# One split place more, one raw place fewer, and one copy moved from VectorE to ScalarE

## The diff under test

The ring of raw units has eight places in place of nine, and the two rings of split parts have five in place of four; `AHEAD` follows and is four in place of three. Every split that is written with `SLOTS` or `AHEAD` is thus that of the next unit. The copy of the transposed probabilities of the own keys goes from VectorE to ScalarE, behind its sister copy, and the semaphore `pt_dve` goes.

```diff
-RAW = 9
-SLOTS = 4
+RAW = 8
+SLOTS = 5
 AHEAD = SLOTS - 1
...
-        pt_dve = sem("pt_dve")
...
             def attended():
                 pe.wait_ge(pt_act, 1)
-                pe.wait_ge(pt_dve, 1)
...
                 if u == 0:
-                    pe.wait_ge(pt_dve, 1)
                     pe.wait_ge(gated_lo, 1)
...
-            weight_hi(2)
-            weight_hi(3)
+            for n in range(2, SLOTS):
+                weight_hi(n)
...
             act.wait_ge(pt_done, 1)
-            nc.scalar.activation(p_t[:, 0, :], bank[:, PT_OLD, :], ACT.Copy).then_inc(pt_act, 1)
+            nc.scalar.activation(p_t[:, 0, :], bank[:, PT_OLD, :], ACT.Copy)
+            nc.scalar.activation(p_t[0:OWN_P, 1, :], bank[0:OWN_P, PT_OWN, :], ACT.Copy).then_inc(pt_act, 1)
...
-            weight_lo(2)
-            weight_lo(3)
+            for n in range(2, SLOTS):
+                weight_lo(n)
...
             weight_lo(U_WI + 6 + AHEAD)
-            dve.wait_ge(pt_done, 1)
-            nc.vector.tensor_copy(p_t[0:OWN_P, 1, :], bank[0:OWN_P, PT_OWN, :]).then_inc(pt_dve, 1)
             weight_lo(U_BG + AHEAD)
```

## The computation

```python
def trunk_layer(x, attend, conv_prev, w_in_l, conv_w_l, w_out_l, wg_l, wu_l, wd_l, g_l, b_l):
    x = layer_norm(DN_ALPHA * x + 0.5 * swiglu(x, wg_l[0], wu_l[0], wd_l[0]), g_l[0], b_l[0])
    y, ks, vs, cs = token_mixer(x, attend, conv_prev, w_in_l, conv_w_l, w_out_l)
    x = layer_norm(DN_ALPHA * x + y, g_l[1], b_l[1])
    x = layer_norm(DN_ALPHA * x + 0.5 * swiglu(x, wg_l[1], wu_l[1], wd_l[1]), g_l[2], b_l[2])
    return x, ks, vs, cs

def token_mixer(x, attend, conv_prev, w_in_l, conv_w_l, w_out_l):
    q, k, v, bg, cg, h = project(x, w_in_l)
    a, k_state, v_state = attend(q, k, v)
    c, conv_state = short_conv(cg * h, conv_prev, conv_w_l)
    y = jnp.concatenate([a, bg * c], axis=-1) @ w_out_l
    return y, k_state, v_state, conv_state
```

## Where the time went without the edit

| what | value |
|---|---|
| median of 3 runs | 327.74 us |
| the profiled execution's own time | 327.76 us |
| its span, slowest core (all cores) | 326.0 us (324.7 to 326.0) |
| TensorE matmul busy | 310.0 us (95%) |
| VectorE busy | 256.0 us (79%) |
| ScalarE busy | 217.5 us (67%) |
| low parts of weights on VectorE, 154 halves | 183.6 us, 1225 ns each |
| high parts of weights on ScalarE, 154 halves | 156.0 us, 1051 ns each |
| DMA | 86.48 MB, mean 265 GB/s |

### One profiled run, no edit

One profiled execution on the slowest core, in us unless ns is written; L12 is line 12 of the kernel. 1 busy time (PEld: TensorE's weight loads), 2 busy tenths in 40 slices (PEclk: granted clock), 3 DMA queues, 4 the chain that ended last, 5 costly groups with the idle time before them and its releaser, 6 DMA issues.

```text
span 326.0 us, 5406 instructions; the slowest of 8 cores (324.7 to 326.0 us)
## 1 busy us (share of the span) xinstructions
PE 310.0 (95%) x2161; PEld 287.7 (88%) x2161; DVE 256.0 (79%) x336; ACT 217.5 (67%) x330; POOL 7.6 (2%) x18
## 2 busy tenths in 40 slices
PE   5899999999999999999999989999999999999990
PEld 5799999999999999999999878679888898888860
DVE  2759898677778864875788899889999878889824
ACT  3668867556655664556567997859987767777720
POOL 0000000000002000010120000000000000000000
PEclk9599999999999999999999999999999999999997
DMA  7999999999529999998611969994999999996001
GB/s 165 339 336 337 339 310 310 338 337 283 190 70 326 323 331 348 321 336 319 212 74 51 329 188 326 311 334 144 319 335 346 338 326 343 346 336 235 31 0 34
DMA packets 16209, 86.48 MB, mean 265 GB/s; under 512 B 2596, under 2 KB 5100, under 8 KB 6260
## 3 DMA queue, kind: packets, MB, share of 16 engines
q1 hardware_dynamic: 16184, 86.14, 79.4%
HBM read 84.98 MB, written 1.15 MB: 264 GB/s over the span
## 4 chain that ended last, share of the span: by engine, by line
PE 82%; DVE 7%; ACT 5%; DMA 2%; issue 2%; SPq 1%; POOL 0%; ACTq 0%; DVEq 0%
PE banks L514 32%; PE banks L516 14%; PE banks L520 11%; PE banks L521 10%; PE banks L522 10%; ACT w_hi L848 3%; DVE w_lo L1135 3%; DMA x_res<-in_x_t 2%; PE banks L605 1%; DVE z_rows L1485 0%; DVE z_rows L1480 0%; ACT L960 0%; PE banks L716 0%; PE banks L802 0%; PE banks L739 0%
## 5 line engine op out<-in xcount | busy, mean ns | idle before, releaser
L1135 DVE TENSOR_TENSOR w_lo<-w_raw,w_hi 128x1024 fp32r<-128x1024 f32 x154 | 183.6, 1225 | 29.9 <-ACT w_hi L848 28.9
L848 ACT ACTIVATE w_hi<-w_raw 128x1024 fp32r<-128x1024 f32 x154 | 156.0, 1051 | 33.5 <-PE banks L516 17.5
L514 PE MATMUL banks<-x_split,w_hi 128*128 128x392 f32 (+1 forms) x368 | 110.2, 370 | 3.7 <-DVE x_split L1191 3.3
L516 PE MATMUL banks<-x_split,w_lo 128*128 128x196 f32 (+1 forms) x368 | 93.9, 255 | 0.0
L514 PEld LDWEIGHTS banks<-x_split,w_hi 128*128 128x128 f32 x368 | 70.4, 191 | 4.9 <-DVE x_split L1191 3.9
L516 PEld LDWEIGHTS banks<-x_split,w_lo 128*128 128x128 f32 x368 | 71.6, 195 | 0.0
L520 PE MATMUL banks<-w_hi,x_hi 128*68 128x256 f32 (+1 forms) x240 | 67.8, 282 | 1.8 <-DVE w_lo L1135 1.6
L522 PE MATMUL banks<-w_hi,x_lo 128*68 128x256 f32 (+1 forms) x240 | 67.3, 280 | 0.0
L521 PE MATMUL banks<-w_lo,x_hi 128*68 128x256 f32 (+1 forms) x240 | 67.2, 280 | 0.0
L514 PE MATMUL banks<-h_hl,w_hi 128*128 128x392 f32 x176 | 51.4, 364 | 0.0
L516 PE MATMUL banks<-h_hl,w_lo 128*128 128x196 f32 x176 | 44.5, 253 | 0.0
(11 more groups left out here) (183 smaller groups left out, 242.4 us busy)
## 6 DMA issues: line engine op xcount, KB each, us to landing
w_raw<-in_weights SPq DMA_DIRECT2D x77, 1024.0 KB, 14.2
w_raw<-in_weights SPq DMA_DIRECT2D x8, 256.0 KB, 7.6
x_res<-in_x_t SPq DMA_DIRECT2D x4, 196.0 KB, 6.2
norm_rows<-in_last_norm SPq DMA_DIRECT2D x1, 544.0 KB
bias_dram<-bias_row SPq DMA_DIRECT2D x1, 512.0 KB
bias<-bias_dram SPq DMA_DIRECT2D x4, 96.0 KB
out_y<-z_rows SPq DMA_DIRECT2D x2, 136.0 KB
out_u<-u_sb SPq DMA_DIRECT2D x1, 144.0 KB
```

Source lines behind the costliest of these rows:

```text
L514: nc.tensor.matmul(out[:, 0:2 * w], part(w_hi, n, at), both, start=start, stop=False)
L516: return nc.tensor.matmul(out[:, 0:w], part(w_lo, n, at), hi, start=False, stop=stop)
L848: nc.scalar.activation(w_hi[:, n % SLOTS, at], raw(n)[:, at], ACT.Copy).then_inc(hi_ready, 1)
L1135: nc.vector.tensor_tensor(w_lo[:, n % SLOTS, at], raw(n)[:, at], w_hi[:, n % SLOTS, at].bitcast(F32), ALU.subtract).then_inc(lo_dve, 1)
```

## A guess before measuring

TensorE was taken to bound the kernel, busy 310.0 of 326.0 us. The only term, 0.6 us from the copy leaving VectorE's stream, gave 327.7 - 0.6 = 327.1 us; predicted 327.0 us, between 326.0 and 328.1 us.

## On the chip

New time over old: 1.0047, so close to no change.

The changed kernel takes 331.01 us (median of 22 runs, 327.7 to 364.36) beside 328.22 us for the kernel before (22 runs, 327.61 to 329.03). The ratio is 1.0047, with a 95% interval of 1.0027 to 1.0067: slower.

What follows compares the result with a forecast made beforehand.

Steps and rivals of the forecast that it cites:

- The mixer: Token mixer, where VectorE splits weights and does the attention's arithmetic in one stream: 0.6 us gained at the end.
- the wait of 1.6 us near 192 us: TensorE's wait of 1.61 us for a low part should go, that part being made one call earlier, by about 188.2 us.
- VectorE's stream up to the gated convolution: From 195.72 us to mix_lo at 204.86 us, with hardly a gap; one unit more of splits does not shorten it.
- the copy that leaves this stream: Mixer: a copy of 0.67 us leaves VectorE, so its next split moves from 200.86 to 200.26 us, 0.6 us.
- the number of units held is the same, and every split is merely one unit further on: Rings: nine raw and four split before, eight and five after; a load still waits for a slot freed at the same moment.
- the first gate part: At the start, ScalarE's copy at 22.93 us comes about 3 us later, at no cost: TensorE needs it two pair units later.
- The slower side: ScalarE waits in order for raw units asked for sooner, delaying silu and parts; PE loses about a microsecond net: 328.8 us; chance 0.12.

## Looking back

### Why the prediction was wrong

The prediction was 327.0 us (326.0 to 328.1), with 0.55 for no change and 0.12 for slower; measured were 331.01 us beside 328.22 us. The change gives the ring of raw units eight places in place of nine, the split parts five in place of four, and one copy to ScalarE. The main cause of the slowdown: in some executions of some cores a weight unit (unit 12, the first behind the six small constant loads) lands late, ScalarE waits for it in program order, and this now delays a small table, `bias_row`, that TensorE must have before unit 11. Where ScalarE waited 7.91 us, TensorE stood still for 5.90 us. With the table's product and TensorE's wait for it taken out, and all else of the change kept, the kernel took 327.64 us beside 328.54 us for the kernel before, and 10 of 10 runs were under 330 us, where 12 of 21 had been over it. The same cut in the kernel before brought 0.65 us, about the product's own 0.61 us, so 0.25 of the 0.90 us stand to the change; what the cut cured is the late executions. The path itself was read in one late execution, in two of its cores.

**The mixer: right in kind and size.** The prediction said that the wait of 1.6 us near 192 us goes, that it cannot reach the end since VectorE's stream up to the gated convolution is unbroken, and that 0.6 us comes from the copy that leaves this stream. The stretch from the attention's scores to the second row statistics behind the output projection fell from 32.12 to 32.16 us to 31.48 to 31.52 us, by 0.64 us. With the rings changed and the copy left on VectorE it was 32.05 to 32.10 us in six of eight cores. The median core went from 325.9 to 325.3 us. The term was forecast at 0.6 us and measured 0.64 us.

**The step that failed: "the number of units held is the same, and every split is merely one unit further on".** From this the prediction concluded that outside the mixer nothing is lost. The sum of places stayed 13, but not what each engine asks for, and when. Three things moved together. First, ScalarE asks for each unit one unit sooner. Second, the constant loads are placed by the ring's size in SyncE's program, so they went from before unit 13 to before unit 12. Together the late unit, which ScalarE asked for behind the part of unit 9, is asked for behind that of unit 7. Third, ScalarE makes one more split before its first part. In core 6 it copied the up part of unit 7 at 48.41 us before, after 0.89 us without work, and at 52.08 us after, without such idle time: it was still behind. With the constant loads two units later in the changed kernel, so that the late unit is again asked for behind the part of unit 9, the kernel took 328.66 us, with 2 of 10 runs over 330 us. With them one unit later it took 330.04 us, and half of the runs were over 330 us.

**The prediction let ScalarE come later at no cost, and so overlooked a dependence.** It said of the first gate part, about 3 us later, that TensorE needs it only two pairs of units later. That held where it was said (in core 1 at 25.39 us in place of 22.86 us, and TensorE did not wait), and it holds for the double-buffered gate and up parts. It does not hold for `bias_row`, which VectorE adds behind the part of unit 9 and for which TensorE waits before unit 11, one unit on. From the two late cores the spare time on this way is read: 4.75 us of waiting gave TensorE 2.07 us, 7.91 us gave 5.90 us, so 2.0 to 2.7 us were absorbed and the rest reached TensorE. The page before could not show it, as nobody waited there; the program did.

**The slower side was named with half of the mechanism and priced too low.** It was said that ScalarE waits in order for raw units asked for one unit sooner, that this delays its silu and parts, and that PE loses about a microsecond more than is gained, 328.8 us. The wait in order was right; the way to TensorE was the table and not the silu. The loss in core 6 was about nine: 334.5 us beside 325.2 us for the same core before. The wait is 5.90 us of it. The rest is mostly the clock. Here are the stretches of that core (busy time by engine with instructions, granted clock, DMA share, GB/s):

```profile
55.00:60.00 5.00, 5.00 (x33) 4.40 (x33) 0.00 (x0) 0.00 (x0) 0.00 (x0) 1.00 0.98 342
60.00:65.00 5.00, 3.25 (x23) 3.01 (x21) 3.44 (x5) 3.96 (x6) 0.00 (x0) 1.00 1.00 333
65.00:70.00 5.00, 0.85 (x3) 0.85 (x4) 4.50 (x6) 3.90 (x6) 0.00 (x0) 0.84 0.98 346
70.00:75.00 5.00, 5.00 (x20) 5.00 (x19) 4.59 (x6) 3.10 (x5) 0.00 (x0) 0.50 1.01 341
```

and the last of them in the kernel before, the same core:

```profile
70.00:75.00 5.00, 5.00 (x37) 5.00 (x36) 3.97 (x5) 3.62 (x6) 0.00 (x0) 1.00 0.99 329
```

After the gap of 5.90 us TensorE ran at a granted clock of 0.50, its lower level of 1.2 GHz: 20 matmuls in 5 us in place of 37. Eleven pairs of matmuls took 75.21 - 69.15 = 6.06 us; at the pace of 0.29 us a pair on either side they take 3.2 us, so about 2.8 us went there, and 5.9 + 2.8 = 8.7 us of the 9.3 us are found. In core 3 a gap of 2.07 us left the granted clock at 1.00. The Trainium skill, "TensorE: Matmul & The Clock Gate", Part 1, says that the clock is passed either at half or in full and falls when the engine idles; the 0.50 here agrees.

**A typical core was forecast where the slowest of eight counts.** The rows were of one core of one execution. A delay that meets 16 of 168 core executions (about one in ten) meets one of eight cores in most runs: in 12 of 21 here. The range of 326.0 to 328.1 us described the usual core.

**What stays open.** Why unit 12 lands so late is shown only in part. In core 6 the DMA went on at 342 GB/s while ScalarE waited, and by 60 us the core had moved about 17.9 MB (265, 340 and 291 GB/s in three stretches of 20 us), some 3 MB more than the 13.6 MB of units 0 to 12, 0.8 MB of x and 0.4 MB of constants. So later units were moving before this one was complete. The trace has the 16 increments by which a load reports that it has landed: for unit 12 in core 6 fifteen came by 51.6 us and the last at 60.4 us, and for unit 13 by 55.3 and at 63.5 us. In core 1 all 16 of unit 12 were there at 52.4 us. So a single one of 16 shares was late, by 8.8 us. The kernel before has it too, in core 4: for unit 13, its first behind the constants, fifteen came by 53.7 us and the last at 58.6 us, where ScalarE, asking later, waited 0.83 us. The late share is thus not new; what is new is how soon it is asked for. The Trainium skill, "DMA: Bandwidth & Descriptors", on why a DMA increments its semaphore by 16, says that a transfer runs on up to 16 engines that finish independently, and that the count is full only when all are done; these increments agree with that. Why one share lagged, and whether the small loads ahead of it are the reason, no run shows. Nor were the two ring sizes changed one at a time, so the shares of the three shifts are not told apart. And with the constant loads moved back by two units the kernel took 328.66 us beside 328.54 us, with a median core of 325.7 us in place of 325.3 us: the 0.6 us of the mixer did not come out at the end, and why is open.

### What to carry to other kernels

When a ring grows at another's cost, do not count places: list for each engine which unit it asks for at each point of its program, which loads stand ahead of that unit in the queue, and what small results stand behind the wait in the same engine's order. An in-order engine that prefetches deeper also blocks its other work sooner, and a single-buffered result (here one PSUM bank with a table) turns that into a stall. On eight cores a rare delay in one core is a common delay of the kernel, so look at the waits of all cores and at how the runs are spread, not only at the median core.

### What the runs showed that was not expected

A product of 8 x 256 outputs, put between the units of the first block, costs TensorE 0.61 us from start to start, where the neighbouring matmul of 392 columns follows its forerunner by 0.09 us; without it the kernel before was 0.65 us faster.

Gaps much shorter than the 5.90 us can be followed by a lower clock too, in some cores. With the rings of the change, the copy left on VectorE and no table product, cores 3 and 4 have the same two gaps on TensorE: 0.45 us ahead of the product with the values, and 0.96 and 0.95 us ahead of the first output unit, all of it 0.6 us earlier in core 4. Core 3:

```profile
195.00:200.00 5.00, 5.00 (x46) 4.74 (x44) 5.00 (x6) 5.00 (x12) 0.00 (x0) 1.00 0.97 359
200.00:205.00 5.00, 3.59 (x16) 1.99 (x15) 4.51 (x11) 1.90 (x8) 0.00 (x0) 1.00 1.00 321
205.00:210.00 5.00, 5.00 (x24) 3.02 (x23) 4.31 (x8) 4.94 (x8) 0.00 (x0) 1.00 1.01 316
```

and core 4:

```profile
195.00:200.00 5.00, 4.56 (x41) 4.17 (x39) 5.00 (x6) 4.97 (x14) 0.00 (x0) 1.00 0.83 290
200.00:205.00 5.00, 4.03 (x16) 2.32 (x17) 4.45 (x12) 1.87 (x8) 0.00 (x0) 1.00 0.98 318
205.00:210.00 5.00, 5.00 (x18) 2.86 (x17) 4.37 (x6) 4.94 (x6) 0.00 (x0) 0.66 1.05 318
```

Both idled 1.41 us between 195 and 205 us, yet core 4 got a granted clock of 0.66 in the next 5 us, with 18 matmuls in place of 24; it is one of the two cores whose mixer stretch took 33.5 us in place of 32.1 us. What set the two cores apart is not shown.
